# Re-ordering the opening of a two-block transformer kernel, and copying attention values one token tile at a time

### What is the reference?

```python
# the parts that the change touches
mod = jnp.dot(jax.nn.silu(c), w_ada[l]) + b_ada[l]
sh1, sc1, g1, sh2, sc2, g2 = jnp.split(mod, 6, axis=-1)
h = rmsnorm(x, norm_mix[l]) * (1.0 + sc1) + sh1
proj = jnp.dot(h, w_in[l])
rq, rk, rv, rg, dq, dk, dv, gate_r, gate_d = jnp.split(proj, list(IN_OFFSETS), axis=-1)
...
```

### What was edited?

The weights of the shift are cut into two halves of 512 columns, each loaded in two pieces of 1 MB. The first half is asked for before x; the other pieces, x and the columns of the scale follow in turn, and the constants come in two parts. The sum of squares is now made by VectorE over the chunks, and four one-column matmuls add it up per token; the root and its reciprocal are taken on a 128 x 4 tile and spread over the partitions by one matmul with ones, whose result the scaling of the chunks reads from PSUM. Shift and scale are worked out in parts, and chunks 0 to 3 are made after the first half of the shift and four dots. The first slab's low parts of quarters 0 to 2 move from GpSimd to VectorE, and its first two quarters are multiplied side by side, chunk by chunk, in two banks. In the value projections TensorE signals each of the first three token tiles in the last quarter; ScalarE copies each tile after its own signal, and splits the last quarter of the next slab after the copies and no longer ahead of them. Semaphore declarations, the calls with the new arguments, and the host's layout of w_shift are left out below.

```diff
@@ -182,7 +182,7 @@
         c_row = flat(twist[:, :, :])
         rel_wide = c_row[0:32, :].rearrange("p (h n) -> p h n", n=P)
         c_act, junk = flat(scratch[:, 0:2, :]), flat(scratch[:, 2:4, :])
-        w_shift = flat(region[:, 0:16, :]).rearrange("p (c n) -> p c n", n=D)
+        w_shift = flat(region[:, 0:16, :]).rearrange("p (i c n) -> p i c n", i=2, c=DC)
         ada = [flat(region[:, 16 + 2 * i:18 + 2 * i, :]) for i in range(4)]
         c_wide = flat(scratch[:, 5:7, :]).rearrange("p (c n) -> p c n", n=P)
         work = roT
...
@@ -192,7 +192,8 @@
         buckets = table[0:32, at:at + VEC]
         lam_p = table[:, at + VEC:at + VEC + P]
         lam_in = table[:, at + VEC + P:at + VEC + 5 * P].rearrange("p (i n) -> p i n", n=P)
-        pos, ang, turn, rstd = scratch[:, 4, :].bitcast(I32), scratch[:, 5, :], scratch[:, 6, :], scratch[:, 7, :]
+        pos, ang, turn = scratch[:, 4, :].bitcast(I32), scratch[:, 5, :], scratch[:, 6, :]
+        spread_of, col_std = scratch[:, 7, :].rearrange("p (t n) -> p t n", n=P), st[:, 0, 0:TT]
         decay = merged[:, 0:4, :]
         r_squares, r_std = merged[:, 4:6, :], scratch[:, 6, :]
         rq, rk = region[:, 0:4, :], region[:, 4:8, :]
...
@@ -263,15 +266,25 @@
                 c = 16 + n
                 sp.dma_start(ada_ring[n % 4], d.w_ada[c // 4][:, (c % 4) * D:(c % 4 + 1) * D]).then_inc(ring_in[n % 4], 16)
 
+            def shift_piece(n):
+                i, first = n // 2, 4 * (n % 2)
+                sp.dma_start(w_shift[:, i, first:first + 4, :], d.w_shift[:, i, first:first + 4, :]).then_inc(w_shift_in[n], 16)
+
+            shift_piece(0)
+            shift_piece(1)
+            scale_column(0)
             sp.dma_start(m.xT[:, :, :], d.x).then_inc(x_in, 16)
-            for i in range(4):
-                sp.dma_start(w_shift[:, 2 * i:2 * i + 2, :], d.w_shift[:, 2 * i:2 * i + 2, :]).then_inc(w_shift_in[i], 16)
-            for n in range(4):
-                scale_column(n)
+            shift_piece(2)
+            scale_column(1)
+            shift_piece(3)
+            scale_column(2)
+            scale_column(3)
             slab_half(0, 0)
             for n in range(4, 8):
                 scale_column(n)
             slab_half(0, 1)
+            sp.dma_start(pos, d.positions.to_broadcast([P, T])).then_inc(pos_in, 16)
+            sp.dma_start(m.const[:, 2 * P:], d.const[:, 2 * P:]).then_inc(rest_in, 16)
             sp.dma_start(m.dn[:, :], d.diff_norm).then_inc(later_in, 16)
             sp.dma_start(m.small[:, :], d.small).then_inc(later_in, 16)
             sp.dma_start(m.sinks[:, :], d.sinks.to_broadcast([P, SWA_HEADS])).then_inc(later_in, 16)
...
@@ -308,15 +321,14 @@
 
         @block.gpsimd
         def _(pool):
-            pool_low(m, pool, 0, 0, (0,))
-            pool.wait_ge(h_split, DC)
-            pool_low(m, pool, 0, 0, (1, 2, 3))
+            pool.wait_ge(m.lows, 3)
+            pool_low(m, pool, 0, 0, (3,))
             for s in range(1, S_MOE):
                 pool_low(m, pool, s, 0)
 
         @block.tensor
         def _(pe):
-            def features(s, acts, banks, free, own_free, first=0, split=None):
+            def features(s, acts, banks, free, own_free, first=0):
                 for j in range(4):
                     pe.wait_ge(m.lows, split_number(s) + j + 1)
                     if first + j >= 4:
...
@@ -341,6 +351,8 @@
                             tok, at = slice(j * P, (j + 1) * P), slice(k * 512, (k + 1) * 512)
                             mm = three_passes(pe, m.bank[j][:, :], [h[0][:, k, tok], h[1][:, k, tok]],
                                               [m.high[:, 0, at], m.low[:, 0, at]], k == 0, k == DC - 1)
+                        if q == 3 and j < TT - 1:
+                            mm.then_inc(tiled, 1)
                     mm.then_inc(m.products, 1)
...
@@ -426,30 +438,59 @@
                     if k == DC - 1:
                         mm.then_inc(m.products, 1)
 
-            pe.wait_ge(const_in, 16)
-            for k in range(DC):
-                pe.wait_ge(squares_sem, k + 1)
-                mm = pe.matmul(m.bank[4][:, :], m.ones, work[:, k, :], start=(k == 0), stop=(k == DC - 1))
-            mm.then_inc(total, 1)
-            pe.wait_ge(c_widened, 1)
-            for k in range(DC):
-                if k % 2 == 0:
-                    pe.wait_ge(w_shift_in[k // 2], 16)
-                for i in range(2):
-                    mm = pe.matmul(m.bank[i][:, :], c_wide[:, k, :], w_shift[:, k, i * 512:(i + 1) * 512],
-                                   start=(k == 0), stop=(k == DC - 1))
-            mm.then_inc(shift_mm, 1)
-            pe.wait_ge(rel_widened, 1)
-            for i in range(SWA_HEADS):
+            def shift_half(i, first):
+                pe.wait_ge(w_shift_in[2 * i + first // 4], 16)
+                for k in range(first, first + 4):
+                    mm = pe.matmul(m.bank[2 + i][:, :], c_wide[:, k, :], w_shift[:, i, k, :], start=(k == 0), stop=(k == DC - 1))
+                if first == 4:
+                    mm.then_inc(shift_mm, 1)
+
+            def distances(i):
                 if i >= 3:
                     pe.wait_ge(dist_sb, i - 2)
                 pe.matmul(m.bank[5 + i % 3][:, 0:VEC], rel_wide[:, i, :], buckets, start=True, stop=True).then_inc(dist_mm, 1)
 
-            features(S_RQ, h, 0, None, r_turned, 0, h_split)
+            pe.wait_ge(c_widened, 1)
+            shift_half(0, 0)
+            shift_half(0, 4)
+            pe.wait_ge(rel_widened, 1)
+            for i in range(3):
+                distances(i)
+            shift_half(1, 0)
+            pe.wait_ge(const_in, 16)
+            pe.wait_ge(summed, 1)
+            for t in range(TT):
+                mm = pe.matmul(m.bank[0][:, t:t + 1], work[:, 0, t * P:(t + 1) * P], m.ones[:, 0:1], start=True, stop=True)
+            mm.then_inc(total, 1)
+            shift_half(1, 4)
+            pe.wait_ge(spread_ready, 1)
+            pe.matmul(m.bank[4][:, :], m.ones, scratch[:, 7, :], start=True, stop=True).then_inc(spread, 1)
+            for i in range(3, SWA_HEADS):
+                distances(i)
+
+            for k in range(DC):
+                pe.wait_ge(h_split, k + 1)
+                for j in range(2):
+                    if k == 0:
+                        pe.wait_ge(m.lows, split_number(S_RQ) + j + 1)
...
+                mm.then_inc(m.products, 1)
             features(S_RK, h, 0, None, r_turned, 4)
             r_scores_of(0)
-            tokens(S_RV, r_turned, 4)
-            tokens(S_RV + 1, r_valued, 0)
+            tokens(S_RV, r_turned, 4, r_tiled)
+            tokens(S_RV + 1, r_valued, 0, r_tiled)
             r_scores_of(1)
             for i in range(HEADS):
                 r_output(i)
...
@@ -552,12 +593,16 @@
                     act.wait_ge(normed, i)
                 act.activation(std, bank[:, :], ACT.Sqrt, bias=m.eps[:, :], scale=1.0 / DV).then_inc(root_of, 1)
 
-            def values(s, into, column, sem):
-                for j in range(4):
+            def values(s, into, column, sem, tiled, base):
+                for j in range(3):
                     act_high(m, act, s + 1, j, 0)
-                m.wait_product(act, s, 3)
                 for j in range(TT):
+                    if j < TT - 1:
+                        act.wait_ge(tiled, base + j + 1)
+                    else:
+                        m.wait_product(act, s, 3)
                     act.activation(into[:, j, column:column + 512], m.bank[j][:, :], ACT.Copy).then_inc(sem, 1)
+                act_high(m, act, s + 1, 3, 0)
 
             def exponents(u):
                 act.wait_ge(maxed, u + 1)
...
+            act.dma_start(m.const[:, 0:2 * P], d.const[:, 0:2 * P]).then_inc(const_in, 16)
             act.dma_start(m.vec[:, :, :], d.vec).then_inc(small_in, 16)
             act.dma_start(m.b_ada[:, :], d.b_ada).then_inc(small_in, 16)
-            act.dma_start(pos, d.positions.to_broadcast([P, T])).then_inc(pos_in, 16)
+
+            def distance_out(i):
+                act.wait_ge(dist_mm, i + 1)
+                act.activation(by_distance[i], m.bank[5 + i % 3][:, 0:VEC], ACT.Copy).then_inc(dist_sb, 1)
+
+            def chunk_high(k):
+                act.wait_ge(scaled, k + 1)
+                act.activation(h[0][:, k, :], work[:, k, :], ACT.Identity, bias=m.mod[:, k:k + 1]).then_inc(rounded, 1)
+
             act.wait_ge(cols_in, 16)
             act.activation(c_wide, bcast(c_cols[:, :], 2, P), ACT.Silu).then_inc(c_widened, 1)
-            act.wait_ge(x_in, 16)
-            for k in range(DC):
-                act.activation(work[:, k, :], m.xT[:, k, :], ACT.Square).then_inc(squares_sem, 1)
             act.wait_ge(c_in, 16)
             act.activation(c_act, c_row, ACT.Silu).then_inc(c_ready, 1)
             act.wait_ge(rel_in, 32)
             act.wait_ge(c_ready, 1)
             act.activation(rel_wide, bcast(rel[:, :], 2, P), ACT.Copy).then_inc(rel_widened, 1)
+            act.wait_ge(x_in, 16)
```

(147 more changed lines are left out.)

### What did one profiled run look like?

One profiled execution on the slowest core, in us unless ns is written; L12 is line 12 of the kernel. 1 busy time (PEld: TensorE's weight loads), 2 busy tenths in 40 slices (PEclk: granted clock), 3 DMA queues, 4 the chain that ended last, 5 costly groups with the idle time before them and its releaser, 6 DMA issues. The chain is left out here.

```text
span 2851.2 us, 35860 instructions
## 1 busy us (share of the span) xinstructions
PE 2720.0 (95%) x13919; PEld 2389.2 (84%) x13919; DVE 2066.6 (72%) x2776; ACT 1375.4 (48%) x1850; POOL 953.0 (33%) x496
## 2 busy tenths in 40 slices
PE   6999998896999999999798999999999999999999
PEld 3768876585888888874776799999999999999999
DVE  5467554465888888870564689988888768888884
ACT  3233124423777777760342334477888633333332
POOL 1425442141222222220222247623333434444430
PEclk9999999997999999999899999999999999999999
DMA  7336321124999999985310335579999999999993
GB/s 264 104 105 249 120 92 57 38 68 157 352 374 383 390 365 362 358 305 228 138 45 30 104 103 167 196 280 349 352 349 347 362 359 364 373 368 376 371 352 110
DMA packets 173996, 703.44 MB, mean 247 GB/s; under 512 B 24928, under 2 KB 52224, under 8 KB 140032
## 3 DMA queue, kind: packets, MB, share of 16 engines
q1 hardware_dynamic: 90432, 459.49, 44.1%
q0 software_dynamic: 47232, 142.66, 13.5%
q10 hardware_dynamic: 36160, 98.97, 9.3%
HBM read 657.50 MB, written 72.88 MB: 256 GB/s over the span
## 5 line engine op out<-in xcount | busy, mean ns | idle before, releaser
L134 PE MATMUL psum<-h_high,peer_high 128*128 128x384 f32 (+1 forms) x1664 | 570.7, 343 | 7.7 <-DVE peer_low L2314 4.5
L135 PE MATMUL psum<-h_low,peer_high 128*128 128x384 f32 (+1 forms) x1664 | 564.6, 339 | 0.0
L136 PE MATMUL psum<-h_high,peer_low 128*128 128x384 f32 (+1 forms) x1664 | 564.5, 339 | 0.0
L2195 ACT ACTIVATE peer_high<-ring 128x1024 fp32r<-128x1024 f32 x268 | 283.0, 1056 | 326.2 <-PE psum L136 326.2
L2314 DVE TENSOR_TENSOR peer_low<-ring,peer_high 128x1024 fp32r<-128x1024 f32 x216 | 264.2, 1224 | 192.9 <-ACT peer_high L2195 186.6
L128 POOL TENSOR_TENSOR mx_slab_low<-mx_half_slab,mx_slab_high 128x1024 fp32r<-128x1024 f32 x88 | 225.2, 2561 | 411.7 <-ACT mx_slab_high L119 400.2
L134 PEld LDWEIGHTS psum<-h_high,peer_high 128*128 128x128 f32 x1664 | 313.7, 189 | 14.6 <-DVE peer_low L2314 5.1
L1362 DVE TENSOR_TENSOR slab_low_moe<-half_slab_moe,slab_high_moe 128x2048 fp32r<-128x2048 f32 x126 | 285.5, 2287 | 51.2 <-ACT slab_high_moe L1311 51.2
L136 PEld LDWEIGHTS psum<-h_high,peer_low 128*128 128x128 f32 x1664 | 313.3, 188 | 5.3
L135 PEld LDWEIGHTS psum<-h_low,peer_high 128*128 128x128 f32 x1664 | 313.7, 189 | 4.7
L2084 POOL DMA_INDIRECT pe_rows<-in_v_rows,pe_place x128 | 203.9, 1593 | 258.4 <-DVE pe_sums L2421 222.5
(11 more groups left out here) (464 smaller groups left out, 5928.4 us busy)
## 6 DMA issues: line engine op xcount, KB each, us to landing
half_slab_moe<-in_weights SPq DMA_DIRECT2D x128, 1024.0 KB, 8.1
ring<-in_weights SPq DMA_DIRECT2D x162, 512.0 KB, 4.5
hT<-in_weights SPq DMA_DIRECT2D x64, 1024.0 KB
ring<-in_v_rows SPq DMA_DIRECT2D x128, 512.0 KB
mx_half_slab<-in_weights SPq DMA_DIRECT2D x44, 1024.0 KB, 5.1
gates_rows<-pe_table ACTq DMA_DIRECT2D x12, 2048.0 KB, 10.4
pe_gt<-gates_rows ACTq DMA_DIRECT2D x16, 1536.0 KB
gelu_rows<-pe_gl ACTq DMA_DIRECT2D x30, 768.0 KB
```

The lines of the kernel that those rows point to most:

```text
L134: pe.matmul(out, w[0], x[0], start=start, stop=False)
L135: pe.matmul(out, w[0], x[1], start=False, stop=False)
L136: return pe.matmul(out, w[1], x[0], start=False, stop=stop)
L2195: act.activation(high[:, g % RING, :], raw[:, g % RING, :], ACT.Copy).then_inc(highs, 1)
```

### How fast was the old version?

| what | value |
|---|---|
| median of 3 runs | 2855.92 us (2852.87 to 2858.41) |
| time of the profiled execution | 2852.98 us |
| its span | 2851.2 us |
| TensorE matmul busy | 2720.0 us (95%) |
| VectorE busy | 2066.6 us (72%) |
| ScalarE busy | 1375.4 us (48%) |
| GpSimd busy | 953.0 us (33%) |
| TensorE busy in the first 21 us | 8.33 us |
| TensorE busy from 35 to 50 us | 7.47 us |

### What was expected?

The prediction took a serial chain to hold TensorE in the opening, and three waits on copies in the values. Gains of about 8 plus 4.5, say 12.4 us, gave 2843.5 us, range 2837 to 2850.5.

### What happened to the run time?

New time over old: 0.9937, so faster.

The changed kernel takes 2837.79 us (median of 5 runs, 2833.22 to 2841.81), against 2854.97 us for the kernel before, measured again beside it (2852.87 to 2858.41): 17.2 us less. The ratio is 0.9937, with a 95% interval of 0.9927 to 0.9948. The forecast was 2843.5 us.

The account below looks back on a forecast made before the run.

Parts of the forecast that it names:

- The order of the opening: Opening: x arrives later, near 16 instead of 9.7, but the chain is shorter; second projection at 67 to 70, 6 to 9 us gained.
- Two quarters with each chunk: First slab's projection: TensorE takes two quarters per chunk, leaving two of about 5.5 us behind, instead of three and a 1.59 wait.
- The values: Value projections: 4 to 5 of the 5.8 us TensorE waits on copies gained; softmax chain may absorb some.
- In series to the end: After opening and values: later stages follow in series, so both gains reach the end, about 8 plus 4.5, say 12.4 us.

### Why was the prediction right in its direction and too small in its size?

**The main cause.** The forecast was a gain of 12.4 us, about 8 from the opening and 4.5 from the copies of the values. The kernel became faster by 17.2 us (2854.97 to 2837.79) through two separate gains of nearly equal size. With the new opening alone it took 2847.08 us and with the new copies of the values alone 2845.98 us, beside 2855.98 us for the kernel before: 8.9 and 10.0 us. The traces show the same: TensorE reached the first retention scores 9.55 us earlier, and gained 9.2 us more at four places around the value projections; the routing stage began 18.8 us earlier.

**The order of the opening: right.** The forecast was that x would come later, near 16 us, and that the shorter chain would make up for it, with chunk 0 ready at about 35 and the last chunk near 54, and the second projection at 67 to 70. The squares began at 17.13, chunk 0 was ready at 34.2, the last at 52.6, and the second projection began at 66.69, where it had begun at 76.35. The forecast of 6 to 9 us for this term (8 in the sum) was a little low: 9.55 us. One reading in it was off. It took the last chunk, at 54, to come about when it did before; but before, that chunk was ready only at 57.25, so it now comes 4.6 us earlier.

**Two quarters with each chunk: right, and the larger half.** The forecast was that TensorE multiplies two quarters of the first slab with each chunk as it arrives, so that only two quarters remain behind the last chunk and not three. With quarters 0 and 1 one after the other again, and all else of the change kept, the first retention scores came 5.75 us later and the kernel took 2841.44 us. The other 3.8 us, by difference, came with the chunks and low parts that are ready earlier; these were not tried apart.

**The values: the step that failed.** The forecast took TensorE's three waits on ScalarE's copies of the value tiles, 5.8 us in the view of waits, and counted 4 to 5 of them, because the softmax chain behind the last might absorb some. So it put this term at 4.5 us. The chain absorbed none, and 9.2 us were gained: 5.76 us of the named waits; 1.03 us at retention's first output; 1.7 us behind the last wait, nearly all of it lower clock; and about 0.2 us for the start behind each of the other three waits. Two readings were missing:

- The wait of 1.03 us before the first output (at 149.15) is put down to a product on VectorE in the view of waits, but the output also waits for all eight copies. With the copies put back it returned under VectorE's name, 1.0 us; with the copies alone changed it was gone, and the third scores followed the second in 6.48 us and not in 7.74.
- Behind the 2.32 us wait at the last value slab the granted clock fell to 0.72, a mix of 2.4 and 1.2 GHz, and the matmuls of the next 7 us took up to 0.63 us and not 0.39. With the old copies at that place alone in the changed kernel, the wait came back, the clock was 0.66 behind it, and TensorE was 4.17 us late at the second transposition of probabilities, not 2.3. In the kernel with the opening alone the same wait left the clock at 1.00 and cost 2.4 us, so this part does not come in each execution.

**Both halves of the edit matter.** When ScalarE waits for the whole last quarter and only the split is moved behind the copies, TensorE waits 0.78, 0.78 and 1.38 us, where it was 1.72, 1.72 and 2.32 before the change and nothing after it. So 0.94 us of each wait go with the moved split, which takes 1.06 us, and the rest with the signals by token tile.

**In series to the end: right, as far as is known.** The gain in the mixer, 18.8 us, is 17.2 us in the medians. What lies behind it took 2188.0 to 2193.9 us in seven profiles of kernels that do not differ there, 2188.0 in the one profile of the kernel before. That is taken to be scatter between executions; what makes it was not traced.

### What carries over to other kernels?

When a group of accumulations ends together and one engine then empties all banks, signal each bank as it is finished, and put any work that is needed only later behind the copies: here four copies of 0.6 us and one split of 1.06 us stood between two projections on the busiest engine. When inputs arrive one by one and slower than TensorE can use them, let each arrival feed two accumulations. In pricing a wait, look also at what stands right behind it: the granted clock, and waits under another engine's name that the program ties to the same event (here 1.6 and 1.03 us beside 5.8).

### What did the runs show of the hardware that was not expected?

A short wait can cost more than itself: 2.32 us idle were followed by a granted clock of 0.72 and 0.66 in two profiles and by 1.00 in a third. The same appears where nothing was changed: around the thirteenth transposition of the softmax the clock was 0.75 in the kernel before (520.60 to 527.30) and in the changed one (501.80 to 508.50), and 1.00 with the opening alone, and 1.7 us went with it. The full clock there was not free. In the three profiles that have it (the opening alone, the quarters one after the other, the moved split without the signals) the clock had fallen to 0.61 or 0.62 about 39 us earlier, behind another wait of 2.9 us, which cost 0.8 us; in the other four it was at 1.00 there and about 0.75 at the later place. What decides between the two places was not found.

Some of VectorE's operations, small ones too, take far longer while GpSimd splits weights. An addition of 128 x 16 took 2.07 us in the opening of the kernel before, during a GpSimd split (42.58 to 45.85), and ended with it (45.88); the next small operation, of 128 x 8, took 0.17 us. The 128 x 2 addition in the same role takes 0.16 us in the changed kernel, where GpSimd is idle then:

```profile
42.58 3.27 POOL L128 TENSOR_TENSOR mx_slab_low<-mx_half_slab,mx_slab_high 128x1024 fp32r<-128x1024 f32 x1 [42.12 <-ACT mx_slab_high L119]
...
43.81 2.07 DVE L817 TENSOR_TENSOR mod<-mod_raw,b_ada 128x16 f32<-128x16 f32 x1
```

```profile
26.63 0.16 DVE L780 TENSOR_TENSOR mod<-mod_raw,b_ada 128x2 f32<-128x2 f32 x1
...
54.14 2.51 POOL L128 TENSOR_TENSOR mx_slab_low<-mx_half_slab,mx_slab_high 128x1024 fp32r<-128x1024 f32 x1 [53.68 <-DVE mx_slab_low L787]
...
54.43 2.50 DVE L922 TENSOR_SCALAR mx_scratch<-mx_scratch,const 128x512 f32<-128x512 f32 x1
56.96 0.43 DVE L923 TENSOR_SCALAR mx_scratch<-mx_scratch 128x512 f32<-128x512 f32 x1
```

One operation of 128 x 512 takes 2.50 us beside a split, and the next of its kind 0.43 us, once the split has ended. The Trainium skill, in "SBUF — State Buffer", section "SBUF: two separate sides", says that VectorE and GpSimd share a pair of ports as an exclusive lock: of a GpSimd operation and a VectorE operation that uses the pair, whichever starts first has it for its whole instruction, and the other waits until the end. The traces agree, with 2.50 us beside a split of 2.51 us that began 0.29 us earlier. By moving three of the first four splits to VectorE (1.22 us each, against 2.51 us on GpSimd) the change also took this contention away from the making of the chunks; the split that GpSimd keeps begins at 54.14, behind the last chunk. How much of the 3.8 us that is was not tried apart.
